# Spare buffers at the start, gate weights loaded earlier, a tail in halves and state updates first in a transformer-like layer

### What does this kernel compute?

```python
h = rmsnorm(x, g_mix)
q, k, v, g, u, sv = split(h @ w_in, 6)                      # (B, S, 512) each
r = chunk_retention(rotary(q), rotary(k) / sqrt(128), v)    # 4 heads of 128, a state carried along S
y_ret = silu(g) * layernorm(r) * ret_norm_g
y_sg = gelu(u) * (blockwise_w_s @ layernorm(gelu(sv)) * sg_norm_g + b_s)   # blocks of 128 positions
x = x + concat(y_ret, y_sg) @ w_out
x = x + square(relu(rmsnorm(x, g_ffn) @ w_ff1)) @ w_ff2     # d_ff = 4096
x = x + sigmoid(rmsnorm(x, g_ple) @ w_gate) * (p @ w_ple)
out = rmsnorm(x, g_final)
```

### What was edited?

- The second tile of the pair gets two yb buffers of its own, laid over the fifth ringF slot (a yb buffer holds the mixers' output of a block, before its transpose into A).
- The retention state's four updates on VectorE, and its copy to bf16 on ScalarE, are ordered as if they were ready 3 us earlier.
- The two units of gate weights are loaded and cast after unit 9 of the first pair's MLP, through the general staging buffers, in place of after the pair's MLP through the buffers of the mixers.
- In the last tile, blocks 2 and 3 are normed with transposes by TensorE (norm_pe, as in the first tiles) in place of DMA transposes, the gate goes block by block in place of half by half, and the final norm of these two blocks works on halves of 512 columns, which are stored apart (final_half). The gate's residual adds move to GpSimd but for the last block.

```diff
-                avail[e].push((op.prio if e == "pe" else (op.seq + op.late, 0) if e == "bulk" else (op.ready, op.seq), op.seq, op))
+                avail[e].push((op.prio if e == "pe" else (op.seq + op.late, 0) if e == "bulk" else (op.ready + op.late, op.seq), op.seq, op))
...
-                        ("psF", self.psF), ("fsc", self.fsc))
+                        ("psF", self.psF), ("fsc", self.fsc),
+                        ("ybX", self.rF[:, 4].rearrange("p (a n) -> p a n", a=2)))
+        S.pool("ybX", 2, True)
...
     def norm_first(self, t, b, A, P):
 
         self.load_x(t, b, True)
-        xs = self.xslot(t, b)
+        self.norm_pe(self.xslot(t, b), b, A, P)
+
+    def norm_pe(self, xs, b, A, P):
+
         y, i, j = self.mean_square(self.xb[:, xs, :], ("x", xs), [A])
...
-        u, g, y, m = S.buf("ug"), S.buf("gs"), S.buf("yb"), S.buf(c.tmp[0])
+        u, g, y, m = S.buf("ug"), S.buf("gs"), S.buf(c.yb[0]), S.buf(c.tmp[0])
+        if c is self.ctx1:
+            self.xbufs.append(y)
...
-        self.tt("pool", lambda: self.yb[:, y.phys, 512:1024], tg, lambda: self.ug[:, u.phys, :], ALU.mult,
+        self.tt("pool", lambda: c.yb[1][:, y.phys, 512:1024], tg, lambda: self.ug[:, u.phys, :], ALU.mult,
...
-                             ALU.mult, ALU.add, [("Sst", h), (bu, None)], [("Sst", h)], n=128)
+                             ALU.mult, ALU.add, [("Sst", h), (bu, None)], [("Sst", h)], n=128, late=-3)
             self.states.append(S.ops[-1])
             self.act(self.Sbf[:, 1 - pin, :], self.Sst[:, :], AF.Copy,
-                     [("Sst", h) for h in range(4)], [("Sbf", 1 - pin)])
+                     [("Sst", h) for h in range(4)], [("Sbf", 1 - pin)], late=-3)
         st, st6 = self.st, self.st6
...
         for n in range(8, 16):
+            if n == 10:
+                gates = [self.unit("M", 8, STAGES, late=0), self.unit("M", 9, STAGES, late=0)]
             self.ff1_pair(n, A, P)
...
-        gates = [self.unit("M", 8, C, late=150), self.unit("M", 9, C, late=150)]
...
-            self.norm(self.xb[:, xs, :], ("x", xs), b, A, "dve" if t == self.NT - 1 else "act")
+            if t == self.NT - 1 and b >= 2:
+                self.norm_pe(xs, b, A, (self.NT, 0))
+            else:
+                self.norm(self.xb[:, xs, :], ("x", xs), b, A, "dve" if t == self.NT - 1 else "act")
...
-        for half in range(2):
-            s, keys = units[half] if units else self.unit("M", 8 + half)
+        last = t == self.NT - 1
+        units = units or [self.unit("M", 8 + half) for half in range(2)]
+        order = [(b, h) for b in range(NB) for h in range(2)] if last else [(b, h) for h in range(2) for b in range(NB)]
+        for b, half in order:
+            s, keys = units[half]
             hsl = slice(half * 512, (half + 1) * 512)
-            for b in range(NB):
-                j = S.buf("msc")
-                bg, bp = S.buf("psM"), S.buf("psM")
-                self.mms(lambda b=b, bg=bg, bp=bp, s=s, hsl=hsl: [
-                    (psM[:, bp.phys, :], self.pp[:, 1, (2 * b + kc) * 128:(2 * b + kc + 1) * 128],
-                     self.wple[:, kc, hsl], kc == 0, kc == 1) for kc in range(2)] + [
-                    (psM[:, bg.phys, :], self.A[:, A.phys, kc, b * 128:(b + 1) * 128],
-                     self.rM[:, s.phys, kc, :], kc == 0, kc == 7) for kc in range(8)],
-                    10, ["pT", "wple", (A, b)] + keys, [(bp, None), (bg, None)], P, reserve=[j])
-                gt, gk = (lambda j=j: self.msc[:, j.phys, :]), (j, None)
-                xs = self.xslot(t, b)
-                self.act(gt, lambda bg=bg: psM[:, bg.phys, :], AF.Tanh, [(bg, None)], [gk], scale=0.5)
-                self.stt(gt, gt, 1.0, lambda bp=bp: psM[:, bp.phys, :], ALU.add, ALU.mult, [gk, (bp, None)], [gk])
-                self.tt("dve" if t == self.NT - 1 else "pool", self.xb[:, xs, hsl], self.xb[:, xs, hsl], gt, ALU.add,
-                        [("x", xs), gk], [("x", xs)])
-                if half:
-                    self.final(t, b)
+            j = S.buf("msc")
+            bg, bp = S.buf("psM"), S.buf("psM")
+            self.mms(lambda b=b, bg=bg, bp=bp, s=s, hsl=hsl: [
+                (psM[:, bp.phys, :], self.pp[:, 1, (2 * b + kc) * 128:(2 * b + kc + 1) * 128],
+                 self.wple[:, kc, hsl], kc == 0, kc == 1) for kc in range(2)] + [
+                (psM[:, bg.phys, :], self.A[:, A.phys, kc, b * 128:(b + 1) * 128],
+                 self.rM[:, s.phys, kc, :], kc == 0, kc == 7) for kc in range(8)],
+                10, ["pT", "wple", (A, b)] + keys, [(bp, None), (bg, None)], P, reserve=[j])
+            gt, gk = (lambda j=j: self.msc[:, j.phys, :]), (j, None)
+            xs = self.xslot(t, b)
+            self.act(gt, lambda bg=bg: psM[:, bg.phys, :], AF.Tanh, [(bg, None)], [gk], scale=0.5)
+            self.stt(gt, gt, 1.0, lambda bp=bp: psM[:, bp.phys, :], ALU.add, ALU.mult, [gk, (bp, None)], [gk])
+            self.tt("dve" if last and b == NB - 1 else "pool", self.xb[:, xs, hsl], self.xb[:, xs, hsl], gt, ALU.add,
+                    [("x", xs), gk], [("x", xs)])
+            if last and b >= 2:
+                if half == 0:
+                    i, q = S.buf("st"), S.buf("xsb")
+                self.final_half(t, b, half, i, q)
+            elif half:
+                self.final(t, b)
...
+    def final_half(self, t, b, half, i, q):
+
+
+        st = self.st
+        xs, hsl = self.xslot(t, b), slice(half * 512, (half + 1) * 512)
+        xk, x = ("x", xs), self.xb[:, xs, hsl]
+        hk = [("hT", 4 * b + 2 * half), ("hT", 4 * b + 2 * half + 1)]
+        o = self.hT[:, 4 * b + 2 * half:4 * b + 2 * half + 2, :].rearrange("p a n -> p (a n)").bitcast(F32)
+        self.act(lambda: self.xsb[:, q.phys, 0:512], x, AF.Square, [xk], [(q, None), (i, half)], scale=1.0 / 32.0,
+                 accum_out=lambda: st[:, i.phys, 12 + half:13 + half])
+        self.tt("dve" if half else "pool", o, x, self.gfin[:, hsl], ALU.mult, [xk, "gfin"], hk)
+        if half == 0:
+            return
+        self.ts(lambda: st[:, i.phys, 0:1], lambda: st[:, i.phys, 12:13], lambda: st[:, i.phys, 13:14], EPS,
+                ALU.add, ALU.add, [(i, 0), (i, 1)], [(i, None)], n=1)
+        y = self.rsqrt(i, 1)
+        r0 = t * TT + b * 128
+        for h in range(2):
+            hk = [("hT", 4 * b + 2 * h), ("hT", 4 * b + 2 * h + 1)]
+            o = self.hT[:, 4 * b + 2 * h:4 * b + 2 * h + 2, :].rearrange("p a n -> p (a n)").bitcast(F32)
+            if h:
+                self.ts(o, o, y, None, ALU.mult, None, hk + [(i, None)], hk)
+            else:
+                self.act(o, o, AF.Identity, hk + [(i, None)], hk, scale=y)
+            self.dma("sp", self.out_d[r0:r0 + 128, h * 512:(h + 1) * 512], o, hk, [], ("st", b, h), 262144)
```

More of the change, by code:

```diff
@@ L390, with __init__ @@
 class Ctx:
-    def __init__(self, qk, qkk, ktok, ktk, v, vk, svn, svk, rot, rotk, bank, tmp):
-        self.bank, self.tmp = bank, tmp
+    def __init__(self, qk, qkk, ktok, ktk, v, vk, svn, svk, rot, rotk, bank, tmp, yb):
+        self.bank, self.tmp, self.yb = bank, tmp, yb
         self.rot, self.rotk = rot, rotk
@@ L506, in declare @@
                        self.v, [("v", b) for b in range(NB)], self.svn, [("svn", b) for b in range(NB)],
-                       self.rot, ["rot"], ("psM", self.psM), ("msc", self.msc))
+                       self.rot, ["rot"], ("psM", self.psM), ("msc", self.msc), ("yb", self.yb))
         hk = [("hT", f) for f in range(32)]
@@ L522, in dma, with act, tt @@
                           lat=1.3 if transpose else 0.5, bulk=bulk, late=late, after=after)
-    def act(self, out, in_, func, reads, writes, n=512, reserve=(), after=(), **kw):
+    def act(self, out, in_, func, reads, writes, n=512, reserve=(), after=(), late=0, **kw):
         self.S.add("act", lambda e: e.activation(out=_ap(out), in_=_ap(in_), func=func,
                                                  **{k: _ap(v) for k, v in kw.items()}),
-                   reads=reads, writes=writes, reserve=reserve, after=after, dur=0.18 + n / 1200.0 + (0.2 if "accum_out" in kw else 0.0))
-    def tt(self, eng, out, in0, in1, op, reads, writes, n=512, after=()):
+                   reads=reads, writes=writes, reserve=reserve, after=after, late=late, dur=0.18 + n / 1200.0 + (0.2 if "accum_out" in kw else 0.0))
+    def tt(self, eng, out, in0, in1, op, reads, writes, n=512, after=(), late=0):
         dur = max(0.26, 0.15 + n / 960.0) if eng == "dve" else max(0.57, 0.13 + n * 0.0023)
         self.S.add(eng, lambda e: e.tensor_tensor(out=_ap(out), in0=_ap(in0), in1=_ap(in1), op=op),
-                   reads=reads, writes=writes, dur=dur, after=after)
+                   reads=reads, writes=writes, dur=dur, after=after, late=late)
     def ts(self, out, in0, s1, s2, op0, op1, reads, writes, n=512, eng="dve"):
@@ L539, in ts, with stt @@
         self.S.add(eng, fn, reads=reads, writes=writes, dur=max(0.26, 0.15 + n / 960.0))
```

(8 more changed lines are left out.)

### What does the profiler show before the change?

One profiled execution on the slowest core, in us unless ns is written; L12 is line 12 of the kernel. 1 busy time (PEld: TensorE's weight loads), 2 busy tenths in 40 slices (PEclk: granted clock), 3 DMA queues, 4 the chain that ended last, 5 costly groups with the idle time before them and its releaser, 6 DMA issues.

```text
span 3138.2 us, 45433 instructions; the slowest of 8 cores (3083.7 to 3138.2 us)
## 1 busy us (share of the span) xinstructions
PE 3066.9 (98%) x14880; PEld 1415.1 (45%) x14880; DVE 1350.0 (43%) x2971; ACT 1157.0 (37%) x1889; POOL 1124.8 (36%) x1101
## 2 busy tenths in 40 slices
PE   7799998999999999999999999999999999999998
PEld 3344433444444444444444444444444444444443
DVE  6663225515445163452615436153451625526133
ACT  5555663333324232342414324233342324423231
POOL 3452223515335152442515325052341514425040
PEclk9899999999999999999999999999999999999999
DMA  8889798587859677686777757677686777856664
GB/s 274 223 212 257 234 265 249 171 246 223 216 177 239 181 228 208 187 233 179 231 199 219 222 175 232 190 234 197 187 228 178 233 208 196 238 163 203 180 189 157
DMA packets 480487, 664.03 MB, mean 212 GB/s; under 512 B 328192, under 2 KB 353024, under 8 KB 460800
## 3 DMA queue, kind: packets, MB, share of 16 engines
q1 hardware_dynamic: 471808, 656.92, 72.8%
q0 software_dynamic: 8448, 4.20, 1.2%
HBM read 526.80 MB, written 60.82 MB: 187 GB/s over the span
## 4 chain that ended last, share of the span: by engine, by line
PE 92%; DMA 4%; DVE 1%; issue 1%; SPq 1%; ACT 1%; POOL 0%; POOLq 0%; DVEq 0%; ACTq 0%
PE psF L551 55%; PE psM L551 36%; DVE rsc L531 1%; DMA A<-xsb 1%; DMA A<-yb 1%; DMA ringM<-mw 1%; SPq L519 1%; DMA ktok<-w_ff 0%; DMA hT<-w_in 0%; DMA pp<-p 0%; DMA xst<-w_ple 0%; SPq L520 0%; DMA hT<-w_out 0%; ACT xsb L525 0%; POOL st L531 0%
## 5 line engine op out<-in xcount | busy, mean ns | idle before, releaser
L551 PE MATMUL psF<-A,ringF 128*128 128x512 bf16 x4096 | 943.8, 385 | 0.0
L551 PE MATMUL psF<-ringF,hT 128*128 128x512 bf16 x4096 | 892.0, 380 | 4.2 <-ACT fsc L525 4.2
L551 PE MATMUL psM<-ringM,A 128*128 128x512 bf16 x3776 | 884.3, 386 | 9.0 <-DMA ringM<-mw 6.7
L531 POOL TENSOR_TENSOR st<-st,mhalf 128x1 f32<-128x1 f32 (+1 forms) x384 | 249.6, 653 | 1209.5 <-DVE st L538 1169.7
L551 PEld LDWEIGHTS psF<-ringF,hT 128*128 128x128 bf16 x4096 | 400.6, 98 | 490.4 <-issue 10.1
L551 PEld LDWEIGHTS psF<-A,ringF 128*128 128x128 bf16 x4096 | 400.3, 99 | 470.3 <-issue 56.8
L551 PEld LDWEIGHTS psM<-ringM,A 128*128 128x128 bf16 x3776 | 372.4, 99 | 462.1 <-issue 67.2
L525 ACT ACTIVATE xsb<-xb 128x1024 bf16<-128x1024 f32 x200 | 210.1, 1051 | 840.2 <-DVE xb L531 799.5
L525 ACT ACTIVATE fsc<-psF 128x512 f32<-128x512 f32 x516 | 304.5, 593 | 579.9 <-PE psF L551 556.2
L531 POOL TENSOR_TENSOR hT<-fsc 128x512 bf16<-128x512 f32 x256 | 281.6, 1100 | 395.6 <-ACT fsc L525 394.3
L531 DVE TENSOR_TENSOR xb<-xb,psF 128x512 f32<-128x512 f32 x144 | 99.0, 687 | 702.5 <-PE psF L551 700.6
(11 more groups left out here) (110 smaller groups left out, 1822.3 us busy)
## 6 DMA issues: line engine op xcount, KB each, us to landing
ringF<-fw SPq DMA_DIRECT2D x460, 512.0 KB, 4.2
ringM<-mw SPq DMA_DIRECT2D x142, 1024.0 KB, 6.3
xb<-x SPq DMA_DIRECT2D x64, 512.0 KB, 6.0
out<-xb SPq DMA_DIRECT2D x64, 512.0 KB, 4.7
xst<-x SPq DMA_DIRECT2D x56, 512.0 KB, 6.5
fw<-ringF SPq DMA_DIRECT2D x32, 512.0 KB, 6.7
rot<-ROT SPq DMA_DIRECT2D x15, 512.0 KB, 5.3
wple<-w_ff SPq DMA_DIRECT2D x14, 512.0 KB, 7.2
```

The lines of the kernel that those rows point to most:

```text
L531: self.S.add(eng, lambda e: e.tensor_tensor(out=_ap(out), in0=_ap(in0), in1=_ap(in1), op=op), reads=reads, writes=writes, dur=dur, after=a ...
L551: last = e.matmul(o, l, r, start=s0, stop=s1)
```

### How fast was the old version?

| what | value |
|---|---|
| time, median of 3 runs | 3393.3 us (3105.29 to 3442.13) |
| the profiled execution's own time | 3139.78 us |
| its span, the slowest core | 3138.2 us (all cores 3083.7 to 3138.2) |
| TensorE (PE) busy | 3066.9 us, 98% of the span |
| VectorE (DVE), ScalarE (ACT), GpSimd (POOL) busy | 1350.0, 1157.0, 1124.8 us |
| share of TensorE in the chain that ended last | 92% |
| DMA | 664.03 MB, mean 212 GB/s |

### What happened to the run time?

The edit saved 0.59% of the run time.

| | before | after |
|---|---|---|
| time, median of 6 runs | 3110.78 us | 3095.09 us |
| lowest | 3105.29 us | 3092.56 us |
| span of the profiled execution | 3138.2 us | 3094.6 us (all cores 3076.1 to 3094.6) |
| busy PE, DVE, ACT, POOL | 3066.9, 1350.0, 1157.0, 1124.8 us | 3037.8, 1332.2, 1158.3, 1129.0 us |
| DMA | 664.03 MB | 663.50 MB |

The ratio of the times is 0.9941, with a 95% interval from 0.9924 to 0.9958: the change takes some 13 to 24 us away. In some executions the cores of one die show a lower clock and the time is some per cent longer, as in the median of 3393.3 us ahead of the prediction; the ratios, and the medians of the experiments, are those of the other executions.

What follows compares the result with a forecast made beforehand. TensorE was taken to bound the steady cycle, leaving gains of about 5 us at the start, 2 in the middle and 4 in the tail: 11 us off 3108 us gives 3097 us, between 3070 and 3135 us.

Steps and rivals of the forecast that it cites:

- Where TensorE is the bound: Steady cycle, 525 to 3100 us: TensorE busy for 2575.00 of 2575.00 us, so changes on VectorE, ScalarE or queues show nothing.
- The rival forecast: Blocks of tiles 3 to 15: state updates passing ready bank evacuations cost 36 us, about 3140 us; no own chance given.
- The start: First 525 us, stretch 100 to 125 us, TensorE idle 12.4 us: more yb buffers and earlier state updates gain about 5 us.
- The middle: From 460 to 525 us, TensorE idle 10.2 us: gate weights leave this stretch, transposes land sooner, gaining 2 us.
- the waits for the projection weights: In the stretch 460 to 525 us: these 10.2 us follow the gate's own release of the ring, and stay.
- The tail: End of the kernel: TensorE transposes replace a 3.04 us DMA transpose, and row halves shrink the end; 2 us each, 4 us.
- The halves: After the last matmul, 9.7 us before the end: with halves of rows, square, scaling and store shrink, gaining 2 us.
- The sum: Whole kernel: the gains of the first 525 us and the tail add up to 11 us, 0.35%.

### Why was the prediction nearly right, and what it had wrong?

**The main cause.** Two parts of the change together make most of the gain of about 15 us: the early gate weights above all, and beside them the two spare yb buffers of the second tile. Count as lost what has gone by, less the matmuls begun by then at their full rate (a median over cores): by 650 us TensorE has lost 87.8 us before and 72.2 us after. With the buffers shared again it is 77.3 us, with the gate weights late again 85.1 us, so the one is worth 5.1 us and the other 12.9 us of the changed kernel. The times, which are too wide to show it alone, say the same: beside the kernel before on the same chip the median is 15.0 us lower with all the change, 10.9 us with the buffers shared again, 2.3 us with the gate weights late again. The early gate weights put alone into the kernel before win 5.2 us of the lost time, and all the change without them 2.7 us, so each seems worth more beside the other; one trace each carries this, and by the times the early weights alone win 8.3 us. What the buffers win at the start is spent before gate weights that come when they came before: with the weights late again TensorE waited 5.7 to 8.5 us for their cast on every core, and on none in the kernel before. The gate weights were moved earlier and into other staging buffers at once; which of the two counts was not tried.

**Where TensorE is the bound.** The prediction said that from 525 us on nothing could show, since TensorE was busy for all of that stretch. It held: idle time there is 1.03 us of 2525 after. The rival forecast, state updates that pass bank evacuations in every block and cost 36 us, did not come: on core 3, from 535 to 2950 us, TensorE idles 3.3 us before, 1.1 us after and 2.4 us with the old order of the updates put back.

**The start, 5 us forecast.** The size was right, in part by luck, since the 5 us were a guess and no sum of rows: from 100 to 200 us the loss fell from 25.1 to 19.4 us, 5.7 us. Of the two reasons given, more yb buffers and earlier state updates, the buffers are the one: with them shared again the loss there is 24.9 us, with the updates in turn 19.9 us. But the term was added as if it were kept, and without the early gate weights most of it is lost again: from 350 to 535 us TensorE then loses 33.7 us, against 26.5 us in the kernel before.

**The middle, 2 us forecast.** This is the step that failed. The prediction let the waits for the projection weights stay, as they "follow the gate's own release of the ring". In the kernel before they followed the gate's last reading only from afar: on core 3 the next weights were asked for 18.0 us after the gate had last read its first unit, and in the changed kernel 4.6 us after. In between, the slots of the ring were copied to the scratch, asked for at 448 us and landed by 463.7 us, and the load then stood behind the stores of the output in the queue until 467 us. With gate weights that are cast before the pair's MLP has ended, the copy is asked for at 340 us. The load leaves at 439 us, 28 us earlier: 13.4 us of this is the shorter way from the gate's last reading, and 14.6 us is the gate itself, which comes earlier. How the 18 us divide between the copy and the order of the queue was not tried. On all eight cores the wait for these weights fell, from 8.1 to 12.5 us before to 4.4 to 6.0 us after, and the loss from 350 to 535 us fell by 7.2 us, not 2. The early gate weights have a price in the same stretch: TensorE now waits 3.3 to 6.7 us for casts of MLP weights on every core, and on none before; with the gate weights late again these waits are gone.

**The tail, 4 us forecast**, 2 us for transposes by TensorE in place of DMA and 2 us for a final norm on halves of rows. It gave some 2.8 us, from the last MLP matmul to the end (27.8 to 25.1 us on core 3; 28.0 with the old tail put back). Of this, 2.5 us lie ahead of the last matmul, where the transposes and the order of the gate by blocks act. The halves gave less than was said: the last matmul still ended 9.5 us before the end, 9.8 before (up to 10.7 on other cores), where 2 us less were forecast. In the chain that ended last, GpSimd's product of a half with the gain now takes 1.59 us, where before VectorE's one operation on the full row, 1.28 us, closed the chain; the halves are more operations, and they share the engines with the gate's own. That this is what eats the 2 us is argued, not shown: the old tail was put back only as a whole.

**The sum.** 11 us were forecast for about 15, with a middle too small by 5 us and a tail too large by 1 us. The time, 3097 us, came out only 2 us above the median of 3095.09 us, and that is luck in part: it was counted down from 3108 us, while the median of before is 3110.78 us, which hides 3 of the 5 us by which the gain was forecast too small.

What stays open: with the yb buffers shared, all else changed, the loss by 650 us is 77.3 us, and with the early gate weights alone 82.6 us. The difference lies in the order of the state updates or in the spread between cores and chips; no run tells them apart.

### What carries over to other kernels?

A gain in one stage is kept only if the next thing that the bounding engine waits for comes earlier as well; here that was a weight load tied to the end of a later stage, and the two had to be moved together. Don't take the last read of a ring slot for the moment at which it is loaded again: here a write-back and then stores ahead in the same queue came between, 18.0 us before and 4.6 us after, so both belong into the estimate. Buffers shared by two interleaved tiles in order of allocation couple the tiles: look in the issue queue for how late the second tile's transfers start.

### What did the runs show of the hardware?

VectorE and GpSimd held each other up in the tail. VectorE's scaling of a full row, 128x1024 float32 with the gain from SBUF, took 1.28 us, in the kernel before with GpSimd idle and here when it began first, and 2.16 us when a GpSimd product had begun before it; GpSimd's additions that began while it ran took 2.18 and 2.24 us in place of 1.27. The timeline of the slowest core after:

```profile
3075.66 1.28 DVE L544 SCALAR_TENSOR_TENSOR xb<-xb,st,gfin_s 128x1024 f32<-128x1024 f32 x1
...
3075.88 3.59 POOL L533 TENSOR_TENSOR xb<-xb,msc 128x512 f32<-128x512 f32 x2 [1.30 <-DVE msc L544]
...
3080.26 1.27 POOL L533 TENSOR_TENSOR xb<-xb,msc 128x512 f32<-128x512 f32 x1 [0.79 <-DVE msc L544]
...
3082.00 1.26 POOL L533 TENSOR_TENSOR hT<-xb,gfin_s 128x512 f32<-128x512 f32 x1
...
3082.19 2.16 DVE L544 SCALAR_TENSOR_TENSOR xb<-xb,st,gfin_s 128x1024 f32<-128x1024 f32 x1
...
3083.23 2.24 POOL L533 TENSOR_TENSOR xb<-xb,msc 128x512 f32<-128x512 f32 x1
```

The product (hT) ends at 3083.26 us; with its 1.28 us from then on VectorE would end at 3084.54 us, and it ends at 3084.35 us. The addition, 1.27 us from there, would end at 3085.62 us, and ends at 3085.47 us. The first of the two additions at 3075.88, put off in the same way to VectorE's end at 3076.93 us, would end at 3078.20 us, and ends at 3078.06 us. (The row of 3.59 us holds that addition, 2.18 us, and one of 1.27 us behind it.) So one seems to have waited for the other each time. The Trainium skill, page "SBUF — State Buffer", section "Who interferes with whom", says that a VectorE instruction with two SBUF inputs contends with a GpSimd instruction that reads SBUF, and that such contention is an exclusive lock; these rows agree, to 0.2 us. What the GpSimd additions cost the tail was not tried alone.
